# Order of the fourth value piece, of the output projections' last steps, and of the release of eight buffers, in a hybrid decoder layer on eight cores

**Trace summary.** The page is one execution under the profiler, slowest core; times in us unless marked ns, Lnnn a source line. Parts: engine busy times, 40 slices in busy tenths (PEclk is TensorE's granted clock), DMA queues, the critical chain, the costliest instruction groups (busy, mean ns, idle before and its releaser), DMA issues.

```text
span 284.5 us, 4045 instructions; the slowest of 8 cores (278.9 to 284.5 us)
## 1 busy us (share of the span) xinstructions
PE 263.8 (93%) x1666; PEld 162.4 (57%) x1666; DVE 102.4 (36%) x158; ACT 77.4 (27%) x122; POOL 59.3 (21%) x57
## 2 busy tenths in 40 slices
PE   5299999999999999999999999999999999999971
PEld 1288545223798999934587639997674333333320
DVE  1595020002877799667645420313312001000001
ACT  2673301002825541422044500414201110000202
POOL 1000200000185977999600000000000000000000
PEclk9999999999999999999999999999999999999996
DMA  5999999999999996259997479837999999999941
GB/s 81 305 324 337 320 333 329 303 348 330 330 351 333 304 320 228 56 176 297 318 338 290 151 224 310 298 131 209 294 331 354 326 339 340 306 323 343 316 179 38
DMA packets 22385, 79.42 MB, mean 279 GB/s; under 512 B 2542, under 2 KB 2926, under 8 KB 22367
## 3 DMA queue, kind: packets, MB, share of 16 engines
q1 hardware_dynamic: 22203, 78.90, 85.6%
q10 hardware_dynamic: 164, 0.27, 0.3%
HBM read 78.90 MB, written 0.26 MB: 278 GB/s over the span
## 4 chain that ended last, share of the span: by engine, by line
PE 63%; SPq 14%; DMA 14%; DVE 4%; issue 2%; ACT 1%; DVEq 0%; ACTq 0%
PE ps L1059 22%; PE ps L1150 17%; SPq L441 12%; DMA raw<-weights 7%; DMA raw_extra<-weights 7%; PE ps L1022 6%; PE ps L1081 5%; PE ps L1168 3%; PE ps L1192 2%; PE ps L1183 2%; PE ps L1006 1%; PE ps L1097 1%; PE ps L1042 1%; SPq L446 1%; DVE w_lo L740 1%
## 5 line engine op out<-in xcount | busy, mean ns | idle before, releaser
L499 POOL TENSOR_TENSOR early<-u,prm 128x496 f32<-128x496 f32 x24 | 40.3, 1703 | 44.8 <-DVE u L844 35.9
L740 DVE TENSOR_TENSOR w_lo<-raw,w_hi 128x1024 fp32r<-128x1024 f32 x14 | 19.1, 1366 | 34.2 <-ACT w_hi L537 27.5
L1059 PE MATMUL ps<-raw,h_own 128*64 128x512 f32 x100 | 28.3, 594 | 0.0
L1150 PE MATMUL ps<-hn_hi,w_hi 128*128 128x264 f32 x128 | 26.9, 291 | 0.7 <-ACT k_sb L591 0.7
L1022 PE MATMUL ps<-w_hi,hn_hi 128*128 128x512 f32 x64 | 26.9, 420 | 0.4 <-DVE w_lo L740 0.4
L1150 PE MATMUL ps<-hn_hi,w_lo 128*128 128x264 f32 x128 | 26.1, 285 | 0.0
L1150 PE MATMUL ps<-hn_lo,w_hi 128*128 128x264 f32 x128 | 26.0, 284 | 0.0
L1022 PE MATMUL ps<-w_hi,hn_lo 128*128 128x512 f32 x64 | 25.7, 401 | 0.0
L537 ACT ACTIVATE w_hi<-raw 128x1024 fp32r<-128x1024 f32 x16 | 16.8, 1052 | 24.0 <-DMA raw<-weights 22.2
L1059 PE MATMUL ps<-raw,xs 128*64 128x512 f32 x96 | 21.9, 597 | 0.0
L1150 PEld LDWEIGHTS ps<-hn_hi,w_hi 128*128 128x128 f32 x128 | 20.0, 188 | 2.1 <-ACT k_sb L591 0.9
(11 more groups left out here) (183 smaller groups left out, 370.0 us busy)
## 6 DMA issues: line engine op xcount, KB each, us to landing
raw<-weights SPq DMA_DIRECT2D x120, 512.0 KB, 18.5
raw_extra<-weights SPq DMA_DIRECT2D x13, 512.0 KB, 14.3
x_rows<-x_all SPq DMA_DIRECT2D x4, 512.0 KB, 9.9
raw_hi<-weights SPq DMA_DIRECT2D x3, 512.0 KB, 16.5
raw_conv<-weights SPq DMA_DIRECT2D x2, 512.0 KB, 12.7
raw_own<-weights SPq DMA_DIRECT2D x2, 512.0 KB, 12.2
raw_third<-weights SPq DMA_DIRECT2D x2, 512.0 KB, 15.9
raw_q<-weights SPq DMA_DIRECT2D x1, 512.0 KB, 18.9
```

The lines of the kernel that those rows point to most:

```text
L499: nc.gpsimd.tensor_tensor(products[PRODUCT_AT[i]], windows, taps, ALU.mult).then_inc(conv_mult, 1)
L740: V.tensor_tensor(lo_of(s), raw_of(s), hi_of(s).bitcast(F32), ALU.subtract).then_inc(split_lo, 1)
L1059: last = mm(ps[f * OWN:(f + 1) * OWN, bank, :], st[:, k, :], raw_of(s)[:, kk * CHUNK:(kk + 1) * CHUNK], start=start and n == 0 and kk == 0 ...
L1150: last = mm(k_ps[:, half], w, a[:, k, half], start=k == 0 and j == 0, stop=k == KT - 1 and j == 2)
```

**Old kernel.**

| what | value |
|---|---|
| time, median of 2 runs | 285.22 us (284.57 to 285.86) |
| time of the profiled execution | 286.62 us |
| its span, slowest core (core 1) | 284.5 us |
| spans of the eight cores | 278.9 to 284.5 us |
| TensorE matmuls busy | 263.8 us (93%) |
| VectorE, ScalarE, GpSimd busy | 102.4, 77.4, 59.3 us |
| moved by DMA | 79.42 MB, mean 279 GB/s |

**Task.**

```python
hn = rms_norm(h_res, norm_mix_gain)
q, k, v, fg = hn @ w_q, hn @ w_k, hn @ w_v, hn @ w_f + b_forget
glu_in = hn @ w_glu + b_glu                     # 2 * D wide
gate_attn, gate_conv = sigmoid(hn @ w_ga), sigmoid(hn @ w_gc)

a = forgetting_attention(q, k, v, fg) @ w_attn_out   # causal, with cumulated log-sigmoid of fg

u = glu_in[..., :D] * sigmoid(glu_in[..., D:])
c = silu(layer_norm(causal_depthwise_conv(u, conv_dw_w, conv_dw_b)))   # 31 taps
c = c @ w_conv_out + b_conv_out

h_res = h_res + (gate_attn * a + gate_conv * c) @ w_out
h_res = h_res + square(relu(rms_norm(h_res, norm_mlp_gain) @ w_mlp_up)) @ w_mlp_down
y = rms_norm(h_res, final_norm_gain)[:, N_META:]
```

**Patch.** Three things. The fourth piece of the first value half is loaded ahead of the 16 GLU pieces, and TensorE uses it, and VectorE and ScalarE copy the values out, before the GLU; half of the forget gate's matmuls now lie before the turning of the GLU's rows and half behind it. In the layer norm's stretch the mean's matmul comes two value tiles later in the order of TensorE, and the variance's one tile later. In AO and WO the last two steps go by column half: the first half of columns of both steps, then the second half, with the transposes of the first half between them; the second half's transposes come after the first step of the next projection. In the last key projection TensorE counts up `hn_used` after every second block of `hn_hi` and `hn_lo`, and the queue loads into the extra buffers in pairs on that count, where it loaded them after the whole projection.

```diff
@@ -104,11 +104,10 @@
 
 _add(("v", 0), (0, 1))
 _add_unit(Q)
-_add(("v", 0), [2])
+_add(("v", 0), (2, 3))
 for _i in range(PER_CHUNK):
     for _c in range(GLU_CHUNKS):
         _add(("glu", _c), [_i])
-_add(("v", 0), [3])
 for _p in range(5):
     _add(("k", _p), [0])
 _add_unit(GA)
@@ -164,8 +163,10 @@
 
 
 MORE_SLOTS = [(PIECE_AT[("v", 1), 1], [CONV_SLOT]), (PIECE_AT[("v", 1), 2], [OWN_SLOT]),
-              (step_of(CO, 3), [THIRD_SLOT]), (PIECE_AT[("k", 6), 0], [HI_SLOT + splits_to("k", 5) % HI]),
-              (PIECE_AT[("k", 7), 0], [EXTRA_SLOT + _i for _i in range(EXTRA)] + [HI_SLOT + splits_to("k", 6) % HI]),
+              (step_of(CO, 3), [THIRD_SLOT]),
+              (PIECE_AT[("k", 6), 0], [HI_SLOT + splits_to("k", 5) % HI]
+               + [EXTRA_SLOT + _i for _pair in zip(range(EXTRA // 2), range(EXTRA // 2, EXTRA)) for _i in _pair]),
+              (PIECE_AT[("k", 7), 0], [HI_SLOT + splits_to("k", 6) % HI]),
               (step_of(AO, 0), [Q_SLOT]), (step_of(AO, 3), [PT_SLOT])]
 SLOT, FORMER_USE = [], []
 _queue = [(_s, -1) for _s in range(RAW)]
...
@@ -432,6 +433,12 @@
             def load(s):
                 if FORMER_USE[s] >= 0:
                     sp.wait_ge(piece_used, FORMER_USE[s] + 1)
+                if EXTRA_SLOT <= SLOT[s] < EXTRA_SLOT + EXTRA and slot_uses(s) == 1:
+                    n = (SLOT[s] - EXTRA_SLOT) % (EXTRA // 2)
+                    if n < EXTRA // 2 - 1:
+                        sp.wait_ge(hn_used, n + 1)
+                    else:
+                        sp.wait_ge(piece_used, PIECE_AT[("k", PAIRS - 1), 0] + 1)
                 if SLOT[s] == CONV_SLOT:
                     sp.wait_ge(conv_s, 1)
                 if SLOT[s] == Q_SLOT:
@@ -580,7 +587,7 @@
                         act.wait_ge(pv_done, 4)
                     A(vals[:, t, :], ps[:, V_BANK + t, :], ACT.Copy).then_inc(v_by_act, 1)
                 act.wait_ge(tail_done, TAIL_FIRST.index(PIECE_AT[("v", v), PER_CHUNK - 1]) + 1)
-                act.wait_ge(small_turned, NTH_COPY[GC if v else "values"] + 1)
+                act.wait_ge(small_turned, NTH_COPY[GC if v else Q] + 1)
                 for h in range(2):
                     A(tail_cols(v_tail, h), tail_sum(1, h), ACT.Copy).then_inc(v_by_act, 1)
 
@@ -622,17 +629,16 @@
             act.wait_ge(wf_in, 16)
             act.wait_ge(const_set, 3)
             A(wf[:, :, 0:H], wf_raw[:, :, :], ACT.Copy).then_inc(wf_hi_s, 1)
-            hi_until(splits_to("v", 0, 2))
+            hi_until(splits_to("v", 0, 3))
             copy_rows(Q, last_of(Q))
             high_q()
-            hi_until(splits_to("v", 0, 3))
+            keep_values(0)
+            hi_until(splits_to("k", 1))
             copy_rows("gates", LAST_GLU)
+            act.wait_ge(v_by_dve, 4)
             copy_rows("values", LAST_GLU)
-            hi_until(splits_to("k", 0))
             act.wait_ge(glu_biased, 2)
             A(ug[:, :, :], ug[:, :, :], ACT.Tanh, scale=0.5).then_inc(glu_gated, 1)
-            keep_values(0)
-            hi_until(splits_to("k", 1))
 
             act.wait_ge(f_step, 3)
             A(f_x[:, :], f_x[:, :], ACT.Abs).then_inc(f_step, 1)
@@ -816,18 +822,18 @@
             scale_x(4)
             low_x(3)
             low_x(4)
-            lo_until(splits_to("v", 0, 2))
+            lo_until(splits_to("v", 0, 3))
             dve.wait_ge(wf_hi_s, 1)
             V.tensor_tensor(wf[:, :, F_LO:], wf_raw[:, :, :], wf[:, :, 0:H].bitcast(F32), ALU.subtract).then_inc(wf_lo_s, 1)
             dve.wait_ge(prm_in_s, 16)
             for rows in (slice(0, TAPS), slice(R_LG, R_CO + 1)):
                 V.tensor_scalar(prm[:, rows, :], prm[:, rows, :], 0.5, None, ALU.mult).then_inc(taps_halved, 1)
             dve.wait_ge(taps_halved, 2)
-            lo_until(splits_to("v", 0, 3))
+            keep_values(0)
+            lo_until(splits_to("k", 1))
 
             dve.wait_ge(piece_used, LAST_GLU + 1)
             V.tensor_copy(halo_rows, ps[:, HALO_BANK, :]).then_inc(halo_copied, 1)
-            lo_until(splits_to("k", 0))
             dve.wait_ge(small_turned, NTH_COPY["gates"] + 1)
             V.tensor_tensor(ug[:, :, HALO:], turned_own(TURN_BANK["gates"]), part(R_BGS), ALU.add).then_inc(glu_biased, 1)
             dve.wait_ge(halo_turned, 1)
@@ -843,8 +849,6 @@
             dve.wait_ge(cst_in, 16)
             V.tensor_tensor(u[:, :, 0:HALO], u[:, :, 0:HALO], valid.unsqueeze(1).broadcast_to([P, KT, HALO]),
                             ALU.mult).then_inc(u_ready, 1)
-            keep_values(0)
-            lo_until(splits_to("k", 1))
 
             dve.wait_ge(f_done, 1)
             dve.wait_ge(bf_in, 16)
@@ -940,7 +944,6 @@
                     dve.wait_ge(piece_used, last_of(WO) + 1)
                 cols = slice(j * CHUNK // 2, (j + 1) * CHUNK // 2)
                 V.tensor_tensor(h_rows[:, cols], ps[:, WO_BANKS[j], 0:CHUNK // 2], x_late[:, cols], ALU.add).then_inc(h_ready, 1)
-            for j in range(2):
                 dve.wait_ge(h_turned, j + 1)
                 V.tensor_tensor(by_pair(h_own[:, :, :])[:, :, j, :, :], pair_turned[j].rearrange("p h (f n) -> p h f n", n=OWN),
                                 by_pair(part(R_G2))[:, :, j, :, :], ALU.mult).then_inc(h_scaled, 1)
@@ -994,18 +997,19 @@
                     last = nc.tensor.transpose(x_banks(i)[:, k, 0:n], x_tile(i)[:, k * P:(k + 1) * P], ident[0:n, 0:n])
                 last.then_inc(x_turned, 1)
 
-            def forget_gate():
+            def forget_gate(first, end):
 
                 pe.wait_ge(wf_lo_s, 1)
                 pe.wait_ge(v_by_act, 1)
                 pe.wait_ge(v_by_dve, 1)
-                for k in range(KT):
+                for k in range(first, end):
                     for src in (hn_hi, hn_lo):
                         for h in range(2):
                             half = slice(h * HALF, (h + 1) * HALF)
                             last = mm(s_ps[0:F_LO + H, half], wf[:, k, :], src[:, k, half], start=k == 0 and src is hn_hi,
                                       stop=k == KT - 1 and src is hn_lo)
-                last.then_inc(f_done, 1)
+                if end == KT:
+                    last.then_inc(f_done, 1)
 
             def value_tile(v, i, t):
 
@@ -1061,29 +1065,35 @@
                             if kk == 1:
                                 last.then_inc(piece_used, 1)
 
-            def halves_unit(unit, st, banks, first=0, end=PER_CHUNK, half_done=None):
+            def half_step(unit, st, banks, n, j, half_done=None):
 
                 what, b = unit
-                for n in range(first, end):
-                    i = ROW_ORDER[what][n]
-                    pieces = [PIECE_AT[(what, 2 * b + f), i] for f in range(2)]
+                i = ROW_ORDER[what][n]
+                pieces = [PIECE_AT[(what, 2 * b + f), i] for f in range(2)]
+                if j == 0:
                     for s in pieces:
                         wait_landed(pe, s)
                     if unit == WO and n % 2 == 0:
                         pe.wait_ge(mixed, n // 2 + 1)
                     if unit == AO:
                         pe.wait_ge(att_s, 2 * i + 2)
-                    final = n == PER_CHUNK - 1
-                    for a, b_ in itertools.product(range(2), range(2)):
-                        j, kk = (a, b_) if final else (b_, a)
-                        k, cols = 2 * i + kk, slice(kk * CHUNK + j * CHUNK // 2, kk * CHUNK + (j + 1) * CHUNK // 2)
-                        for f, s in enumerate(pieces):
-                            last = mm(ps[f * OWN:(f + 1) * OWN, banks[j], 0:CHUNK // 2], st[:, k, :], raw_of(s)[:, cols],
-                                      start=n == 0 and kk == 0, stop=final and kk == 1)
-                            if j == 1 and kk == 1:
-                                last.then_inc(piece_used, 1)
-                        if final and j == 0 and kk == 1:
-                            last.then_inc(half_done, 1)
+                for kk in range(2):
+                    k, cols = 2 * i + kk, slice(kk * CHUNK + j * CHUNK // 2, kk * CHUNK + (j + 1) * CHUNK // 2)
+                    for f, s in enumerate(pieces):
+                        last = mm(ps[f * OWN:(f + 1) * OWN, banks[j], 0:CHUNK // 2], st[:, k, :], raw_of(s)[:, cols],
+                                  start=n == 0 and kk == 0, stop=n == PER_CHUNK - 1 and kk == 1)
+                        if j == 1 and kk == 1:
+                            last.then_inc(piece_used, 1)
+                if half_done is not None:
+                    last.then_inc(half_done, 1)
+
+            def turn_half(j, rows, ready, done):
+
+                pe.wait_ge(ready, j + 1)
+                for f in range(2):
+                    cols = slice((2 * j + f) * P, (2 * j + f + 1) * P)
+                    last = nc.tensor.transpose(pair_block[j][:, f, :, :], rows[:, cols], ident[:, :])
+                last.then_inc(done, 1)
 
             def glu_step(i):
 
@@ -1148,6 +1158,8 @@
                         for h in range(2):
```

(68 more changed lines are left out.)

**Outcome.** The edit hardly moved the run time (+0.26%).

The changed kernel takes 285.56 us (median of 43 runs), the kernel before 284.76 us (median of 42): a ratio of 1.0026, 95% interval 1.0016 to 1.0037. It became slower by 0.8 us, where 283.1 us were forecast. Three of the 43 runs took 302 to 325 us at a lower clock on one die; the ratio, 285.49 to 284.76 us, leaves them out. (The forecast started from 285.2 us, the median of the two runs known then.)

A forecast was written before the change was run, and what follows sets the result against it. TensorE was taken to bound the kernel, busy 263.8 of 284.5 us on core 1, the slowest. The terms summed to 285.2 - 4.8 + 2.9 = 283.3 us; the forecast was 283.1 us, range 280.6 to 285.4.

The forecast's parts named there:

- The mechanism: Layer norm's stretch: with the mean two tiles later, TensorE waits 1.4 and 2.1 us for splits; loses about 2.9 us.
- The earlier loads: Last key piece, 188 to 192 us: loads in pairs start about 4 us sooner, and TensorE's 2.4 us wait vanishes.
- The prediction's doubt that other cores gain less: Other cores wait less for DMA at the end, so they gain less and may then set the time.
- The value piece: 60 to 82 us: waits for the fourth value piece's landing and the forget gate's copied values go, nearly all of 1.2 us.
- The later start of the convolution: After the GLU: the convolution starts some 4 us later, but GpSimd's idle time absorbs it.
- The handovers: After the two output projections, 200 to 220 us: 0.86 us idle; with the transposes' latency hidden, 1.2 us gained.

The follow-up runs named there:

- run 6: Not a label: "were run 6 and 4 times" counts runs of two kernels, pairs alone (282.36 us) and the changed kernel with the norm's order put back (282.27 us).
- the pairs and handovers: The kernel before with the extra buffers loaded in pairs and the output projections' last steps by column half; on the second chip 298.24 us, ratio 0.9974.

**Why the prediction was wrong.**

- **The main cause.** The change makes the kernel slower because it asks for the layer norm's mean two value tiles later and for the variance one tile later. With that order put back alone the changed kernel took 282.27 us instead of 285.56; with that order alone the kernel before took 287.82 us instead of 284.74. The later matmuls hold up VectorE, which then splits the third and fourth value pieces later, and TensorE waits for them. So this order costs 3.1 to 3.3 us, more than all the rest of the change brings (284.74 to 282.27 us, 2.5 us).
- **The mechanism was foreseen, and nearly its size.** The prediction saw that VectorE makes the third and fourth value pieces' splits behind the norm's steps, and that TensorE would wait 1.4 us for the one and 2.1 for the other, where it waited 0.4 before. It called that 2.9 us more; its own terms make 3.1. The waits grew from 0.4 to 2.9 us (1.1 for the third piece, 1.8 for the fourth), which is 2.5 us, and the whole stretch by 2.8 us on cores whose clock did not fall. The two differ because the view counts a wait from the end of the last matmul, while matmuls in a row start 0.23 us apart and last 0.39: a wait holds up the next start by some 0.2 us more than its length.
- **The clock was missed.** The prediction had no term for it. Behind these waits two of eight cores of the profile ran at half speed for 3.4 us: the granted clock was 0.59 in the 3 us from 159 us and 0.84 in the next, on core 0, and 1.00 on core 1. 0.5 of full speed is 1.2 GHz. The stretch took 46.5 us on these two cores and 44.9 on the six others, so 1.6 us. The page of the Trainium skill "TensorE: Matmul & The Clock Gate", section "Part 1: The HAM clock gate (the "warmup" mystery)", says that "the default state is throttled, and activity releases the throttle"; the trace agrees in that the fall follows the idle time and ends under work. The metric is the slowest core, and in the profile that was core 0, one of the two. In 25 of the 41 executions behind the measured ratio the slowest core had a mean clock of 0.991 or less; in the 38 executions that stand for the kernels without the new order no core had. Over the cores above that value the median of the longest span is 282.8 us, over all cores 283.5 us; from this I estimate that the clock makes about 0.7 us of the time. No run isolates it: the kernel with the waits filled with matmuls ran only on a chip with another clock.
- **The earlier loads were right, in cause and size.** For the release of the extra buffers in pairs the prediction counted 2.4 us, the wait for the last pieces on the slowest core. Alone they took the kernel from 284.74 to 282.36 us, 2.4 us, and no core waited for weights at the end. That the number fits this well is partly luck: it came from one core of one execution, and the mean core gained 1.4 us. The prediction's doubt that other cores gain less was true, but they did not set the time.
- **The value piece was the step that failed most.** For the fourth value piece ahead of the GLU the prediction counted the two waits between 60 and 82 us, 1.2 us, as won. They did vanish (up to the first key projection TensorE gained 1.2 us), but the time came back at once: from there to the first scores it took 1.0 us more, 0.8 of it a new wait for the forget gate's decay or the copied keys. Alone, this part took 285.08 us against 284.74, a ratio of 1.0009 (0.9991 to 1.0027), nothing. The chain through VectorE and ScalarE from the GLU and the forget gate to the first scores was not priced. The later start of the convolution, 3 to 4 us on the cores looked at, was absorbed, as foreseen: the mean's matmul did not wait for its sums.
- **The handovers were too large a term.** For the transposes behind the two output projections 1.2 us were forecast. The way from the first AO matmul to the first MLP matmul became 1.0 us shorter, but one pair of transposes moved from there into the MLP, which takes 60.1 us instead of the 59.6 us of a kernel without that move: 0.5 us net, by the traces.
- **The sum.** Forecast were -4.8 + 2.9 = -1.9 us, or 283.3 us; that the forecast then says 283.1 us has no term behind it. The runs add up part by part: the pairs take the kernel from 284.74 to 282.36 us (-2.4), the value piece and the handovers on top to 282.27 us (-0.1), and the norm's order to 285.56 us (+3.3), in all +0.8. Of the gap of 2.7 us to the forecast, 2.3 us thus lie in the value piece and the handovers, which were to bring 2.4 us together, and 0.4 us in the norm's order with its clock. The two kernels in between were run 6 and 4 times, and their ratios are known to some 0.25% (0.7 us). How the 2.3 us divide is known less well: the value piece alone gave 0 to +0.3 us, and the 0.5 us of the handovers stand in the traces only.

**What to carry to other kernels.**

A matmul that starts a chain on other engines is to be issued as soon as its input is there, not where it separates tiles evenly: here the splits that TensorE itself needed stood behind that chain on VectorE, and 2.8 us of delay at the head came out as 2.5 us of waits. A wait that is removed ahead of a dependent chain is worth only what is left after the chain's next meeting point; price the way to that point before counting it; here 1.2 us were gained and 1.0 us given back. And when buffers come free all at once, look at whether the transfers stand still before that moment; releasing six of eight buffers during the last use, and not after it, was worth 0.9% here.

**What the runs showed of the hardware.**

Behind two waits of TensorE of 1.1 and 1.8 us, with 6.1 us of full work between them, two of eight cores ran at half speed for 3.4 us, in the profiles of two kernels; no core of the kernels with a single wait of 0.4 us there did. Which of the cores fall changes from one execution to the next.

One chip ran all eight cores at a mean granted clock of 0.99 to 1.00, with TensorE busy for 93% of the span. Another ran the kernel before at a mean of about 0.92 and took 299.14 us instead of 284.74, 5% more; the traces of two other kernels there show 0.81 in stretches of 4 to 25 us, and 1.00 between them. The Trainium skill, "TensorE: Matmul & The Clock Gate", section "Part 1: The HAM clock gate (the "warmup" mystery)", tells of a limit for a whole die at 13/16 of the clock, which is 0.81. The second chip's rows agree with that figure, and not with a whole die: with the pairs and handovers cores 0 and 1 fell first at 35 us, cores 2 and 3 of the same die at 23 us, and each pair of neighbours has a pattern of its own. The first chip's profiles do not show the figure at all. Comparisons of a few tenths of a per cent are thus only good within one chip.
